# Sixth query chunk ahead of the third retention chunk, and the last retention chunk in two parts

## The chip, the cores and the metric

The kernel runs on the 8 cores of one Trainium2 chip. Each core has a tensor engine (PE; its weight loads are shown as PEld), a vector engine (DVE), a scalar engine (ACT), a general engine (POOL), a sync engine (SP) that here issues all transfers, and 16 DMA engines. Every engine takes its own instructions in program order and waits on semaphores for the others. The metric is the device time in microseconds of the slowest core. The cores don't exchange data during the run.

## What is computed

One step of a one-layer streaming encoder, on 1024 prompt rows and 32 sample rows with a past of 512.

```python
h = rms_norm(x, norm1)
z = h @ w_in              # q_r k_r v_r g_r (4 x 128 each), q_a k_a v_a (8 x 64 each), q_i, k_i, w_i
o_r, s_new = retention_chunkwise(rope(q_r), rope(k_r), v_r, s0, block)
y_r = silu(g_r) * group_norm(o_r) * gn_gain
scores = sum_h w_i[h] * relu(q_i[h] . k_i)          # indexer
keep = top_k(scores, min(256, L // 4))              # per query, of the admissible keys
y_a = softmax(q_a . k_a[keep]) @ v_a[keep]
x = x + concat(y_r, y_a) @ w_out
x = x + square(relu(rms_norm(x, norm2) @ w_up)) @ w_down
y = rms_norm(x, norm_final)
```

Outputs are y, the new attention keys and values, the indexer keys and the retention states.

## The kernel before

Each core owns 128 prompt rows and 4 sample rows. It projects queries for its own rows alone, but keys and values for all rows: seven tiles of other cores' rows (tiles 0 to 6), its own tile (tile 7) and the 32 sample rows (tile 8; tile 9 are its own 4 of them). There is no exchange; every core recomputes the keys it needs.

The input projection is cut into chunks of 256 columns of the weights, 1 MB each: Q0 to Q7 (queries: Q0, Q1 indexer, Q2, Q3 attention, Q4, Q5 retention, Q6, Q7 the gate), R0 to R3 (key and value of one retention head), A0 to A3 (keys and values of a pair of attention heads) and a small tail. So the sixth query chunk is Q5, the third retention chunk is R2 and the last is R3. `WEIGHTS` lists the chunks in the order of their loads; a chunk's place in it is its number. For fp32 accuracy a chunk is split in two parts: ACT copies the high part (item "split"), and POOL or DVE makes the low part by a subtraction (item "low", line 1143 on POOL and line 1629 on DVE); PE then makes 24 matmuls for a tile (line 1191). Chunks with a number below `SHARED` have their low part made wholly by one engine (POOL, after the tail chunk); from `SHARED` on DVE and POOL make half each (`low_blocks`). Sample rows go through a short product without a split ("sm", line 1238), from which a product picks rows (line 1203).

The order of all engines' work is one list, `timeline()`. `product(...)` appends a product of PE and moves a clock by one; `later(n, item)` appends an item once n more products are there. `chunk(kind, n, tiles)` appends the sample product and the tiles of a chunk, `queries(j)` the three products of a query chunk and later its rotation ("qr", on POOL for Q2 and above) and its transposes ("pt"). `attention(p)` places the steps of head pair p: four steps (two heads, prompt and sample) with scores ("qk", line 1356), masking on DVE (line 1709), exponential on ACT (line 1057), transposes of the probabilities ("tr"; ACT copies the high, DVE the low part), and products with the values ("pv", line 1386). `finish(h, k)` places the three steps of retention head h ("rf1" to "rf3"; DVE reads the result in line 1763 and the following ones), "rn" normalises all four heads (Sqrt on ACT, then DVE lines 1782 and 1787) and "gate" applies Silu on ACT (line 987). Every engine walks the same list and does what it has in each item, so the list sets the order on each engine.

The selection of the kept keys ("select", 0) is one long chain on DVE: counts over the scores (lines 1514 and 1555) with tiny instructions on a 128x2 state between them, then the marking (lines 1578 to 1591). It stands in the list behind the products of Q3; the first masked score of pair 0 needs it. After A3 come "mix" (transposes of the retention heads' outputs on PE), the output projection without pair 3 ("part", line 1447), which is interleaved with pair 3's attention, and then the output, up and down weights, streamed through twelve slots that lie over the buffers of the projection stage (`LATE_SLOTS`: slots 2, 3 lie over one half of `w_split`, slots 4, 5 over the other).

## Time and profile before

| | us |
|---|---|
| times of three runs | 577.97, 579.47 and 622.23 |
| median | 579.47 |
| the profiled execution, its own time | 577.36 |
| its span, slowest core (core 0) | 575.6 |
| PE busy | 500.4 (87% of the span) |
| PE weight loads busy | 452.0 (79%) |
| DVE busy | 286.1 (50%) |
| ACT busy | 222.3 (39%) |
| POOL busy | 223.5 (39%) |
| moved by DMA | 70.88 MB |

The profile comes from one execution, on the slowest of its cores. The span is the time from the first to the last instruction. Busy shares are means over stages with different limits: the projections and the selection fill the first 400 us, and the streamed weights of the output projection and the feed-forward layer the last 120 us. An engine's row in a timeline gives the start, the length, the line and what is written from what; a bracket at the end gives the engine's idle time just before and what ended it.

### The profile page before, as it was taken

The numbers are of one execution on the slowest core, as the hardware profiler recorded it, in microseconds if no ns is written. First come the engines' busy times: TensorE is split into PE (matmuls) and PEld (weight loads), VectorE is DVE, ScalarE is ACT, GpSimd is POOL, SyncE is SP. The second block draws the span as 40 slices with busy tenths as digits, with TensorE's granted clock in tenths as the row PEclk, the third lists the DMA queues.
The fourth block names the chain that finished last, engine by engine and source line by source line (L and its number), as shares of the span: only waits on it lengthen the run. The fifth ranks groups of instructions, "written<-read, shape, count | busy, mean of one in ns | idle before, by whom it ended". The sixth has DMA issues, their size and how long they took to land.

```text
span 575.5 us, 10444 instructions; the slowest of 8 cores (568.1 to 575.6 us)
## 1 busy us (share of the span) xinstructions
PE 500.4 (87%) x3927; PEld 452.0 (79%) x3927; DVE 286.1 (50%) x652; ACT 222.3 (39%) x547; POOL 223.5 (39%) x391
## 2 busy tenths in 40 slices
PE   2646988689889795999989999999798999999994
PEld 2344966489879694879868969999687999999994
DVE  1285578999999998544454343223435311100002
ACT  2637566444442522553657554324433211100002
POOL 0453153797996564747735544333300000000000
PEclk9967988789979998999999999999788899999997
DMA  8968311202120210221142120081297999996000
GB/s 240 293 184 265 115 31 46 75 1 83 29 85 2 92 56 0 74 79 42 28 143 78 34 95 0 1 234 52 76 313 252 296 303 337 339 306 205 2 1 38
DMA packets 20834, 70.88 MB, mean 123 GB/s; under 512 B 4232, under 2 KB 11272, under 8 KB 14128
## 3 DMA queue, kind: packets, MB, share of 16 engines
q1 hardware_dynamic: 20784, 70.21, 38.6%
q8 instruction: 32, 0.52, 0.4%
q14 instruction: 18, 0.15, 0.1%
HBM read 68.44 MB, written 1.76 MB: 122 GB/s over the span
## 4 chain that ended last, share of the span: by engine, by line
PE 58%; DVE 27%; issue 5%; ACT 5%; DMA 4%; POOL 1%; SPq 1%; ACTq 0%; DVEq 0%
PE psum L1182 20%; PE psum L1191 19%; DVE mask_bias L1514 6%; DVE mask_bias L1555 6%; PE psum L1210 3%; DMA idx_score<-in_xT_other 3%; PE psum L1356 2%; PE psum L1262 2%; DVE select_state L1558 2%; PE psum L1386 2%; PE psum L1447 2%; DVE select_state L1533 2%; PE psum L1336 1%; DVE x_split L1623 1%; PE psum L1238 1%
## 5 line engine op out<-in xcount | busy, mean ns | idle before, releaser
L1191 PE MATMUL psum<-w_split,x_split 128*128 128x256 f32 x1344 | 175.7, 289 | 0.4 <-ACT att_qT L909 0.4
L1191 PEld LDWEIGHTS psum<-w_split,x_split 128*128 128x128 f32 x1344 | 167.8, 195 | 2.6 <-ACT att_qT L909 1.4
L909 ACT ACTIVATE z_tiles<-psum,rms 128x256 f32<-128x256 f32 (+1 forms) x64 | 30.1, 471 | 93.8 <-PE psum L1191 87.3
L736 POOL TENSOR_TENSOR rope_tmp<-z_tiles,sin 128x64 f32<-128x64 f32 (+1 forms) x64 | 22.6, 353 | 94.5 <-ACT z_tiles L909 93.4
L1143 POOL TENSOR_TENSOR w_split<-w_raw,w_split 128x1024 fp32r<-128x1024 f32 (+1 forms) x13 | 47.1, 3622 | 31.2 <-ACT w_split L909 30.8
L1182 PE MATMUL psum<-h,w_late 128*128 128x132 f32 x512 | 59.1, 279 | 0.0
L1182 PEld LDWEIGHTS psum<-h,w_late 128*128 128x128 f32 x512 | 59.0, 193 | 0.0
L1182 PE MATMUL psum<-u,w_late 128*128 128x132 f32 x512 | 57.8, 276 | 0.0
L1182 PEld LDWEIGHTS psum<-u,w_late 128*128 128x128 f32 x512 | 57.7, 190 | 0.0
L1191 PE MATMUL psum<-w_split,own_split 128*128 128x256 f32 x336 | 48.3, 306 | 8.5 <-DVE w_split L1629 5.2
L1191 PEld LDWEIGHTS psum<-w_split,own_split 128*128 128x128 f32 x336 | 45.7, 211 | 9.9 <-issue 9.9
L738 POOL TENSOR_TENSOR z_tiles<-z_tiles,cos 128x128 f32<-128x128 f32 (+1 forms) x64 | 33.0, 516 | 5.0
L739 POOL TENSOR_TENSOR z_tiles<-z_tiles,rope_tmp 128x128 f32<-128x128 f32 (+1 forms) x64 | 32.2, 503 | 5.0
L1514 DVE TENSOR_SCALAR_CACHE_REDUCE mask_bias<-heads_out,select_state 128x1024 bf16<-128x1024 bf16 (+1 forms) x34 | 33.4, 1021 | 0.6
L1555 DVE TENSOR_SCALAR_CACHE_REDUCE mask_bias<-heads_out,select_state 128x1024 bf16<-128x1024 uint16 (+1 forms) x32 | 33.4, 1081 | 0.6
L1598 DVE SCALAR_TENSOR_TENSOR u_relu<-psum,rstd_mid 128x264 f32<-128x264 f32 x16 | 6.9, 432 | 46.2 <-PE psum L1182 45.8
L1826 DVE TENSOR_TENSOR x<-psum,x 128x264 f32<-128x264 f32 x4 | 1.7, 432 | 55.9 <-PE psum L1182 55.9
L1057 ACT ACTIVATE att_probs<-att_probs,att_low 128x1024 f32<-128x1024 f32 (+1 forms) x16 | 15.2, 949 | 34.5 <-DVE att_low L1709 34.5
L1723 DVE TENSOR_TENSOR att_pT<-psum,att_pT 128x512 fp32r<-128x512 f32 (+2 forms) x32 | 12.7, 416 | 28.7 <-ACT att_pT L909 28.6
L747 DVE TENSOR_TENSOR att_k_split<-z_tiles,att_k_split 128x128 fp32r<-128x128 f32 (+1 forms) x39 | 12.8, 329 | 26.5 <-ACT att_v_split L909 26.5
L909 ACT ACTIVATE w_split<-w_raw 128x2048 fp32r<-128x2048 f32 (+1 forms) x14 | 25.4, 1812 | 0.4 <-DMA w_raw<-in_w_chunks 0.4
L1356 PE MATMUL psum<-att_kT,att_qT 128*128 128x512 f32 (+2 forms) x64 | 16.9, 388 | 9.9 <-DVE att_low L1709 7.6
(225 smaller groups left out, 784.7 us busy)
## 6 DMA issues: line engine op xcount, KB each, us to landing
w_late<-in_w_chunks SPq DMA_DIRECT2D x36, 1024.0 KB, 9.6
w_raw<-in_w_chunks SPq DMA_DIRECT2D x15, 1024.0 KB, 5.8
x_in_more<-in_xT_other SPq DMA_DIRECT2D x5, 512.0 KB, 11.1
...
```

What stands on the lines that cost most here:

```text
L736: eng.tensor_tensor(b[:, :, 0, :], v[:, :, 1, :], tab(s[0], r, heads, half), ALU.mult)
L738: chain(eng.tensor_tensor(flat_d, flat_x, tab(c, r, 2 * heads, half), ALU.mult))
L739: return eng.tensor_tensor(dst, dst, tmp, ALU.add)
L909: return act.activation(out, in_, ACT.Copy, scale=scale)
L1057: act.activation(pr[0:M[k], n % 2, 0:WIDTH[k]], pr[0:M[k], n % 2, 0:WIDTH[k]], ACT.Exp, scale=-1.0, bias=low[0:M[k], n:n + 1], accum_out=d ...
L1143: pool.tensor_tensor(lo, raw(c)[:, k, 0:w], hi.bitcast(F32), ALU.subtract).then_inc(w_lo_pool, 1)
L1182: ins = pe.matmul(banks[:, b, 0:OWN], w[:, k, b * P:(b + 1) * P], moving(k), start=first and k == 0, stop=last and k == KT - 1)
L1191: ins = pe.matmul(ps[0:r, bank, 0:w], tile_split(t, a, k), halves[:, b, k, 0:w], start=q == 0, stop=q == len(passes) - 1)
L1210: return pe.transpose(out, src, ident[0:r, 0:r])
L1356: ins = pe.matmul(scores[0:M[k], a:b], qaT[:, part, 2 * p + h, QC[k]], kT[:, h, BASE[k] + a:BASE[k] + b], start=part == 0, stop=part == 1)
L1514: ins = dve.tensor_scalar(view(bias, k), view(upper, k), one(t, k).bitcast(F32), float(KMAX - TOPK[k]), op, ALU.add, accum_out=one(cnt, k))
L1555: ins = dve.tensor_scalar(view(bias, k), view(lower, k), one(low_thr, k), one(above, k), ALU.is_ge, ALU.add, accum_out=one(cnt, k))
```

## The change

The list of chunks gets a new order: Q5 comes right behind Q4 and ahead of R2, Q6 ahead of A1, and R3 ahead of A2. `SHARED`, from which on DVE makes half of a low part, moves from Q5 to Q6; Q5 and R2 are the chunks with numbers 9 and 10 and are now both made by POOL alone. R3's nine tiles are cut: tiles 7, 8 and 0 come between Q7 and A2, with pair 1's attention, and tiles 1 to 6 behind A2, with pair 2's, whose last steps reach into A3. The gate stands behind Q7 as before, but that is now ahead of R3's first tiles. The finishes of heads 2 and 3 and the normalisation come later in A3. The split buffers and two pairs of late slots are exchanged accordingly.

```diff
@@ -70,15 +70,15 @@
 N_CONST = _n
 
 
-WEIGHTS = [("Q", 0), ("Q", 1), ("R", 0), ("tail", 0), ("Q", 2), ("Q", 3), ("A", 0), ("R", 1), ("Q", 4), ("R", 2), ("Q", 5), ("A", 1),
-           ("Q", 6), ("Q", 7), ("A", 2), ("R", 3), ("A", 3)]
+WEIGHTS = [("Q", 0), ("Q", 1), ("R", 0), ("tail", 0), ("Q", 2), ("Q", 3), ("A", 0), ("R", 1), ("Q", 4), ("Q", 5), ("R", 2), ("Q", 6),
+           ("A", 1), ("Q", 7), ("R", 3), ("A", 2), ("A", 3)]
 WEIGHTS += [("O", j) for j in range(4)] + [("U", j) for j in range(16)] + [("D", j) for j in range(16)]
 CHUNK_NO = {w: c for c, w in enumerate(WEIGHTS)}
 FIRST_O = CHUNK_NO[("O", 0)]
 TAIL_CHUNK = CHUNK_NO[("tail", 0)]
 Q_COLS = [Q_I, Q_I + CW, Q_A, Q_A + CW, Q_R, Q_R + CW, G_R, G_R + CW]
 Q_KIND = "iiaarrgg"
-LATE_SLOTS = (0, 1, 2, 3, 4, 5, 6, 7, 8, 9, 10, 11)
+LATE_SLOTS = (0, 1, 4, 5, 2, 3, 6, 7, 8, 9, 10, 11)
 RAW = len(LATE_SLOTS)
 
 
@@ -96,7 +96,7 @@
 
     if c in WHOLE:
         return None
-    return c % 2 if c <= CHUNK_NO[("tail", 0)] or c == CHUNK_NO[("Q", 3)] else (c + 1) % 2
+    return c % 2 if c <= CHUNK_NO[("tail", 0)] or c in (CHUNK_NO[("Q", 3)], CHUNK_NO[("A", 3)]) else (c + 1) % 2
 
 
 def before_in(slot_of, c):
@@ -108,7 +108,7 @@
     return 16 * sum(1 for b in range(c + 1) if raw_slot(b) == raw_slot(c))
 
 
-SHARED = CHUNK_NO[("Q", 5)]
+SHARED = CHUNK_NO[("Q", 6)]
 
 
 def hi_count(c):
@@ -202,20 +202,18 @@
             if kind == "A" and 3 <= i < 3 + CACHED:
                 cache(n, 9 + i - 3)
 
-    def queries(j):
+    def queries(j, at=8):
         product(("sm", "Q", j))
         product(("Q", j, T_OWN))
         product(("Q", j, T_MINE))
         if Q_KIND[j] != "g":
             if Q_KIND[j] == "r":
-                at = 8 if j % 2 == 0 else 5
                 for k in range(2):
                     later(at + 2 * k, ("qr", j, k))
             else:
-                at = 0
                 tl.append(("qr", j))
             for k in range(2):
-                later(at + (4 if Q_KIND[j] == "r" else 3), ("pt", j, k))
+                later(at + 4 if Q_KIND[j] == "r" else 3, ("pt", j, k))
 
     def attention(p, start=0):
 
@@ -282,34 +280,35 @@
     chunk("A", 0)
     split_later(("Q", 4))
     chunk("R", 1)
+    split_later(("Q", 5))
+    queries(4)
     split_later(("R", 2))
-    queries(4)
-    split_later(("Q", 5))
+    queries(5, 9)
+    split_later(("Q", 6))
     chunk("R", 2, TILE_ORDER[:4])
     attention(0)
     chunk("R", 2, TILE_ORDER[4:])
     split_later(("A", 1), 1)
-    queries(5)
-    split_later(("Q", 6))
+    queries(6)
+    split_later(("Q", 7))
     finish(0, 5)
     chunk("A", 1)
-    split_later(("Q", 7), 1)
+    split_later(("R", 3), 1)
     attention(1)
-    queries(6)
-    split_later(("A", 2), 1)
     queries(7)
     tl.append(("gate",))
-    split_later(("R", 3))
+    split_later(("A", 2), 1)
+    chunk("R", 3, TILE_ORDER[:3])
     finish(1, 8)
     chunk("A", 2)
     split_later(("A", 3))
     attention(2)
-    chunk("R", 3)
+    chunk("R", 3, TILE_ORDER[3:])
     later(1, ("load", CHUNK_NO[("O", 1)]))
     later(2.5, ("load", CHUNK_NO[("O", 3)]))
-    finish(2, 2)
-    finish(3, 5)
-    later(7.5, ("rn",))
+    finish(2, 5)
+    finish(3, 7)
+    later(9.5, ("rn",))
     chunk("A", 3)
     attention(3)
     tl += [("x1",), ("load", FIRST_O + RAW - 1)]
@@ -796,7 +795,7 @@
                         sp.wait_ge(w_hi, hi_count(prev))
                     low_ready(sp, prev)
                     sp.wait_ge(product, raw_use(prev))
-                elif raw_slot(c) in (2, 3):
+                elif raw_slot(c) in (4, 5):
                     sp.wait_ge(product, last_use(CHUNK_NO[("R", 3)]))
                 elif c >= FIRST_O:
                     sp.wait_ge(product, last_use(CHUNK_NO[("A", 3)]))
```

What follows are pieces of the order on three engines. Lines of the changed kernel behind line 205 have numbers lower by one.

On POOL, from the low part of chunk number 9 on (`w_split`; `ret_own_kv` is the rotation of R2's tile 7), before:

```order
L1143 TENSOR_TENSOR w_split<-w_raw,w_split 128x2048
L736 TENSOR_TENSOR rope_tmp<-ret_own_kv,sin 128x64
L737 TENSOR_TENSOR rope_tmp<-ret_own_kv,sin 128x64
L738 TENSOR_TENSOR ret_own_kv<-ret_own_kv,cos 128x128
L739 TENSOR_TENSOR ret_own_kv<-ret_own_kv,rope_tmp 128x128
L1143 TENSOR_TENSOR w_split<-w_raw,w_split 128x1024
```

and now:

```order
L1142 TENSOR_TENSOR w_split<-w_raw,w_split 128x2048 x2
L735 TENSOR_TENSOR rope_tmp<-ret_own_kv,sin 128x64
L736 TENSOR_TENSOR rope_tmp<-ret_own_kv,sin 128x64
L737 TENSOR_TENSOR ret_own_kv<-ret_own_kv,cos 128x128
L738 TENSOR_TENSOR ret_own_kv<-ret_own_kv,rope_tmp 128x128
L1142 TENSOR_TENSOR w_split<-w_raw,w_split 128x1024
```

Before, one full low part (R2's) is followed by R2's first rotation and a half part of 1024 columns (Q5's). Now there are two full ones in a row (Q5's and R2's), and the half part behind the rotation is Q6's.

On ACT, around the gate (Silu on `gate`, with its table load; `att_probs` are the exponentials of pair 1's steps and `att_pT` the copies of transposed probabilities), before:

```order
L909 ACTIVATE small_groups<-psum 128x256
L909 ACTIVATE att_pT<-psum 128x512
L909 ACTIVATE w_split<-w_raw 128x2048
L909 ACTIVATE gate<-psum,rms 128x256
L909 ACTIVATE att_pT<-psum 128x512
L909 ACTIVATE gate<-psum,rms 4x256
L909 ACTIVATE heads_out<-psum 64x256
L909 ACTIVATE att_pT<-psum 128x512
L1057 ACTIVATE att_probs,att_den<-att_probs,att_low 4x544
L987 ACT_TABLE_LOAD
L987 ACTIVATE gate<-gate 128x512
L988 ACTIVATE gate<-gate 4x512
```

and now:

```order
L908 ACTIVATE att_kT<-psum 128x2x128
L1056 ACTIVATE att_probs,att_den<-att_probs,att_low 128x1024
L908 ACTIVATE gate<-psum,rms 4x256
L908 ACTIVATE att_kT<-psum 128x2x32
L1056 ACTIVATE att_probs,att_den<-att_probs,att_low 128x1024
L986 ACT_TABLE_LOAD
L986 ACTIVATE gate<-gate 128x512
L987 ACTIVATE gate<-gate 4x512
L908 ACTIVATE small_groups<-psum 128x256
L908 ACTIVATE att_pT<-psum 128x512
L908 ACTIVATE w_split<-w_raw 128x2048
```

The table load and the two Silu instructions stood behind the exponential of the third step (4x544); they now stand behind that of the second (128x1024), ahead of the first copy of transposed probabilities and of the next chunk's split.

On PE, between the third step of head 2 (lines 1426 and 1427, now 1425 and 1426) and the first step of head 3 (transposes of `ret_own_kv`) in A3, before:

```order
L1426 MATMUL psum<-ret_own_kv,att_probs 128x128
L1427 MATMUL psum<-att_probs,ret_qT 128x128
L1426 MATMUL psum<-ret_own_kv,att_probs 4x128
L1427 MATMUL psum<-ret_s,ret_qT 4x128
L1191 MATMUL psum<-w_split,x_split 128x256 x24
L1210 MATMUL psum<-consts,ret_own_kv 128x128
L1210 MATMUL psum<-consts,ret_own_kv 128x32
L1336 MATMUL psum<-ident_r,att_k_split 128x128 x2
L1191 MATMUL psum<-w_split,x_split 128x256 x24
```

and now:

```order
L1425 MATMUL psum<-ret_own_kv,att_probs 128x128
L1426 MATMUL psum<-att_probs,ret_qT 128x128
L1425 MATMUL psum<-ret_own_kv,att_probs 4x128
L1426 MATMUL psum<-ret_s,ret_qT 4x128
L1209 MATMUL psum<-consts,ret_own_kv 128x128
L1209 MATMUL psum<-consts,ret_own_kv 128x32
L1335 MATMUL psum<-ident_r,att_k_split 128x128 x4
L1190 MATMUL psum<-w_split,x_split 128x256 x24
```

Before, a tile product (24 matmuls of line 1191) stood between them. Now head 3's transposes follow directly, and the tile product comes behind them.

## Rows read from the trace of the kernel before

**Rows 1.** The table of cores: span and mean granted TensorE clock

```profile
core 0: 575.6 us, clock 0.932
```

**Rows 2.** Part 4 of the page: the chain that ended last, by engine

```profile
PE 58%; DVE 27%; issue 5%; ACT 5%; DMA 4%; POOL 1%; SPq 1%; ACTq 0%; DVEq 0%
```

**Rows 3.** Timeline of DVE, core 0: start us, length us, instruction, idle before

```profile
132.83 1.28 DVE L1514 TENSOR_SCALAR_CACHE_REDUCE mask_bias<-heads_out,select_state 128x1024 bf16<-128x1024 bf16 x1
...
134.84 2.43 DVE L1533 TENSOR_SCALAR select_state<-select_state 128x2 uint32<-128x2 f32 x1
...
202.28 0.17 DVE L1558 TENSOR_SCALAR select_state<-select_state 128x2 f32<-128x2 f32 x1
...
207.34 2.05 DVE L1558 TENSOR_SCALAR select_state<-select_state 128x2 f32<-128x2 f32 x1
...
226.64 1.22 DVE L1709 CUSTOM_DVE_ANT_0 att_probs<-psum,mask_bias 128x1024 f32<-128x1024 f32 x1
```

**Rows 4.** Waits of PE, core 0: us in total, times, longest us

```profile
PE psum L1356 <- DVE att_low L1709: 7.9, 3, 6.8
...
PE psum L1191 <- POOL w_split L1143: 3.3, 1, 3.3
```

**Rows 5.** Timeline of PE, core 0, 200 to 248 us

```profile
200.03 4.59 PE L1191 MATMUL psum<-w_split,own_split 128*128 128x256 f32 x24 [3.30 <-POOL w_split L1143]
...
218.09 3.02 PE L1191 MATMUL psum<-w_split,x_split 128*128 128x256 f32 x24
227.92 2.08 PE L1356 MATMUL psum<-att_kT,att_qT 128*128 128x512 f32 x4 [6.80 <-DVE att_low L1709]
...
238.44 1.07 PE L1238 MATMUL psum<-w_raw,x_sample_cols 128*32 128x256 f32 x16
...
241.56 3.08 PE L1191 MATMUL psum<-w_split,own_split 128*128 128x256 f32 x24
...
247.06 0.60 PE L1203 MATMUL psum<-small_groups,consts 128*4 128x256 f32 x2 [0.66 <-ACT gate L909]
```

**Rows 6.** Timeline of POOL, core 0: three low parts

```profile
132.69 4.56 POOL L1143 TENSOR_TENSOR w_split<-w_raw,w_split 128x2048 fp32r<-128x2048 f32 x1 [2.52 <-ACT w_split L909]
...
195.36 4.52 POOL L1143 TENSOR_TENSOR w_split<-w_raw,w_split 128x2048 fp32r<-128x2048 f32 x1 [2.38 <-ACT w_split L909]
...
206.97 2.40 POOL L1143 TENSOR_TENSOR w_split<-w_raw,w_split 128x1024 fp32r<-128x1024 f32 x1
```

**Rows 7.** Timeline of ACT, core 0: a split, then the gate

```profile
198.14 1.91 ACT L909 ACTIVATE w_split<-w_raw 128x2048 fp32r<-128x2048 f32 x1 [0.94 <-DMA w_raw<-in_w_chunks]
...
303.51 1.28 ACT L987 ACT_TABLE_LOAD   x1
...
305.34 0.61 ACT L988 ACTIVATE gate<-gate 4x512 f32<-4x512 f32 x1
```

**Rows 8.** Timeline of PE, core 0, pair 1's second value product

```profile
307.47 0.74 PE L1386 MATMUL psum<-att_pT,att_v_split 128*128 128x256 f32 x4 [1.33 <-DVE att_pT L1723]
```

**Rows 9.** Timeline of DVE, core 0: end of head 2, then the normalisation

```profile
387.92 0.29 DVE L1763 COPY heads_out<-psum 128x128 f32<-128x128 f32 x1 [2.68 <-PE psum L1427]
...
388.83 0.24 DVE L1767 BATCH_NORM_AGGREGATE ret_mv<-ret_bn 128x2 f32<-128x6 f32 x2
...
405.56 2.13 DVE L1782 TENSOR_SCALAR heads_out<-heads_out,ret_mv,ret_rs 128x128 f32<-128x128 f32 x8 [2.78 <-ACT ret_rs L1091]
407.72 1.28 DVE L1787 TENSOR_TENSOR heads_out<-heads_out,gate 128x512 f32<-128x512 f32 x2
```

**Rows 10.** Timeline of PE, core 0, the end of A3

```profile
406.82 0.62 PE L1203 MATMUL psum<-small_groups,consts 128*32 128x256 f32 x2
...
411.30 1.91 PE L1210 MATMUL psum<-consts,heads_out 128*128 128x128 f32 x8 [0.30 <-ACT z_tiles L909]
```

**Rows 11.** Windows, core 0: length, busy us per engine, PEclk, DMA share, GB/s

```profile
414.00:424.00 10.00, 9.24 (x39) 8.48 (x40) 2.40 (x8) 3.67 (x8) 0.00 (x0) 0.57 0.70 190
424.00:447.00 23.00, 20.96 (x165) 19.44 (x164) 11.99 (x41) 7.51 (x20) 0.00 (x0) 0.92 0.89 308
```

## The prediction

> **What bounds the kernel now.** I read the table of cores first. The slowest core spans 575.6 us [rows 1], the profiled execution took 577.36 us in all, so 1.8 us lie around the span. The median shown is 579.47 us, 2.1 us above that execution; I make the sum against 577.36 and add 0.5 at the end. On the chain that ended last PE has 58% and DVE 27% [rows 2]. The DVE share lies mostly in the selection of the keys, which ends just ahead of 226.6 us, when DVE starts the first masked score of attention pair 0 [rows 3]. PE works beside the selection as long as it has products that don't need it, and then stands. The waits on PE show two holes in this neighbourhood: 6.8 us for that first masked score and 3.3 us for a low half of a weight chunk that POOL makes [rows 4]. Behind 228 us PE is again the bound almost everywhere, so a microsecond of product taken from behind 228 us and put into a hole is a microsecond won, if the hole stays where it is.
>
> **Moving the sixth query chunk, the gain.** Its block on PE is the sample product at 238.44 us (about 1.0 until PE goes on), the own product at 241.56 us (3.08 long, 2.9 until the next row) and its two picked rows at 247.06 us (0.60): 4.5 us [rows 5]. These go ahead of the retention chunk R2. Before, PE waits until 200.03 us for R2's low half; afterwards the same wait stands before Q5's own product, because chunk number 9 is split in the same place. That product again takes 4.6 us, as here after a wait [rows 5], so it ends at 204.6; the picked rows and R2's sample product need 1.3, and R2 can start at 205.9, not at 200.03. From the end of its first tile to the end of the fifth full one PE took 204.62 to 221.11, 16.5 us [rows 5]; with 3.1 for the first, PE comes to the waiting score product at 225.5 us. With the score row at 227.92 unmoved that would shrink the hole from 6.8 to 2.4 us and give the whole 4.5 us.
>
> **The same move, the price on DVE.** The hole's end is DVE's, and DVE is held by POOL. When POOL makes a low half of 128x2048 (4.56 us from 132.69, 4.52 us from 195.36 [rows 6]), the small DVE instruction on the two-column selection state that starts meanwhile ends only with it: 2.43 us from 134.84 to 137.27, while POOL ended at 137.25; an unhindered one takes 0.17. The half-size piece (2.40 us from 206.97 [rows 6]) made one last 2.05 us. The count of 1024 columns at 132.83 ran beside POOL and took its 1.28 us [rows 3].
> The new order puts more of this inside the selection. Chunk 9 is Q5 and chunk 10 is R2, both whole on POOL since the sharing with DVE now begins at chunk 11 (Q6). So POOL makes 2048 columns at 195.36, again 2048 columns when ACT has the split ready (ACT's next split runs 198.14 to 200.05 [rows 7]), that is 200.1 to 204.7, and then 1024 columns of Q6 behind R2's first rotation, about 211.4 to 213.8. Before there were 2048 and 1024. The small DVE instruction at 202.28 [rows 3] is held until 204.7: 2.3 us. For Q6's half the chance of where a count stands decides; the count that starts near 210.0 covers about half: 1.3 us. The 1.9 us of the former half-size piece fall away (2.05 less 0.17). Net 1.7 us. The rotations of Q4 now run on POOL ahead of the selection's end, not behind it, 8 short instructions at least; I add 0.5 us. Together 2.2 us, with bounds of 0.4 (Q6's half wholly beside a count, 2.3 less 1.9) and 4.3 (it holds DVE 2.2, and the rotations 1.7).
> PE's waiting score product thus starts at about 230.1 us. PE is ready at 225.5, so it isn't late; 4.6 us of the hole remain. This part gives 2.2 minus 4.5, −2.3 us.
> The Trainium skill, SBUF — State Buffer, "Who interferes with whom", states that the port pair which VectorE and GpSimd share is an exclusive lock; under "SBUF: two separate sides" it counts DVE instructions with two SBUF inputs too. The held rows above agree for small ones; by the page DVE's two-input passes of the marking can be held as well, which would put the hole's end up to 3 us later and the kernel at about 583.5 us.
>
> **Last retention chunk in two parts, beside pair 1.** Pair 1 had Q6 and Q7 and the start of A2 as cover, and has now Q7, the first three tiles of R3 and the start of A2: until the fourth score product both have three full tiles, two or more picked rows and two sample products. What moves is the gate. Its Silu with the table load holds ACT from 303.51 to 305.95 [rows 7], behind the exponential of the third step; it cost PE the wait of 1.33 us at 307.47 [rows 8]. Now it stands before the first copy of transposed probabilities, with nothing but R3's first tile to cover it, and ACT's split of the next chunk behind it. I count its 2.44 us as exposed, less the 1.33 it cost: +1.1 us, bounds −1.3 (hidden now) and +2.4 (both).
>
> **Second part, beside pair 2.** Every step of pair 2 has a full tile or a sample product between itself and the next, before and after: 0. But the retention finishes come later and closer. Head 3's first step now follows head 2's third step directly, with no product between, and it waits until DVE has read head 2's output: from PE's last matmul there (DVE begins at 387.92) to the end of DVE's aggregate (388.83 plus 0.24), 1.15 us [rows 9]. PE was never idle there before: +1.2 us, bounds 0 and 1.2. And pair 2's last value product is followed in the same tile gap by a key transpose of pair 3 that uses its PSUM bank and so waits for DVE's reading; no row shows this adjacency; between nothing and the 1.15 of the like wait just named I take 0.5.
>
> **The end of A3.** Let T be the end of A3's last product, 407.44 us (406.82 plus 0.62) [rows 10]. The retention normalisation (a table load for Sqrt, then DVE 405.56 to 409.00 [rows 9]) was called two products before T and was done at T+1.6; PE's transposes of the mixed heads started at T+3.9, held by late copies [rows 10]. Now it is called behind the last product. Counting from T: ACT's copy of the last tile and DVE's reciprocals to about T+1.3, the table load 1.28 [rows 7], the roots 0.3, DVE 2.16 and 1.28 [rows 9]: T+6.4. The transposes start 2.6 us later than before relative to T, and the attention of pair 3 is queued behind them on PE. Bounds 1.3 (called right at T) and 3.9. DMA is no term: output weights and their waits keep their places relative to R3 and A3, only slots 2, 3 and 4, 5 change roles.
>
> **Sum.** 577.4 − 4.5 + 2.2 + 1.1 + 1.2 + 0.5 + 2.6 = 580.5 us; with 0.5 for the median, 581.0 us.
>
> **Rivals.**
> *The gain survives.* The hole's end hardly moves (0.4) and the normalisation and the gate are half hidden: 577.4 − 4.5 + 0.4 + 0.3 + 0.6 + 1.9 = 576.1, with any mix of these 573 to 578.5 us. For it: PE's idle time in the A3 stretch was already there before; against it: both small instructions that met a POOL piece were held [rows 3]. Chance 0.30.
> *The costs are larger than sized.* Selection +4.3, gate +2.4, end +3.9: 577.4 − 4.5 + 4.3 + 2.4 + 1.7 + 3.9 = 585.2, 583.5 to 590 us. The page's lock on two-input passes belongs here. Chance 0.20, of which 0.07 for the page's case alone.
> *The clock on the other side of 2%.* After PE's idle time at T the granted clock was 0.57 of full from 414 to 424 us, the lower level, and 0.92 from 424 to 447 [rows 11]. PE will now idle 6 us there, not 3 and bits. If the lower level lasted through all of pair 3's attention, the 21 us of busy PE there at 0.92 [rows 11], 19 us at full clock, could take 38: up to +17 on the 580.5. It decides once more than 10 us of that work runs at the lower level beyond what does now, which no stretch of this profile comes near. Chance 0.04.
> *Everything hides.* Both holes of the neighbourhood go (4.5 and the waits beside pair 1) and PE keeps full clock at T: below 568. Chance 0.02.
> The forecast, 578.5 to 583.5 us, has 0.44.
>
> **How the numbers follow.** The range of 573.5 to 587 us reaches over the first rival and into the second, and leaves out less than 2 in 10. A measurement of this kernel tells about 2% (11.6 us) from no change. Faster by over that 0.02, slower by over that 0.05, within it 0.93.
>
> **What would show it.** Right steps: two POOL pieces of 2048 columns back to back before 205 us; a small DVE instruction of more than 2 us near 202; the first masked score at 228 to 230 us, not 226.6; PE's wait before it 4 to 5 us; a wait of PE for DVE's copy or aggregate between the finishes of heads 2 and 3; the mix transposes over 6 us behind A3's last product; a wait of about 2 us at pair 1's first value product. Wrong: a first masked score at 226.6 (then the gain is whole), or one after 232; no longer wait at T; a 1.2 GHz stretch that goes beyond the start of pair 3's second head.

## The result

The changed kernel takes 604.18 us in the median of four runs (603.08 to 607.17), beside 579.80 for the kernel before (577.97 to 622.23 in the same four rounds). The ratio is 1.042 with a 95% interval of 1.034 to 1.050: slower, by far more than the forecast of 581.0 us and outside its range. The profiled execution took 603.21 us.

From here on, a *low pair* is a pair of neighbouring cores (0 and 1, 2 and 3, and so on) of which one takes over 588 us. Where a trace is there, the reason is a granted clock of 0.81 of full in the streamed stage, and it came to both cores of a pair, within 0.5 us of each other.

The table of cores of the changed kernel (answers to [rows 1], where the slowest core had 0.932):

```profile
core 0: 600.6 us, clock 0.901
...
core 3: 601.4 us, clock 0.890
```

Windows of the changed kernel on core 3 (columns as in [rows 11]; the last but two is the granted clock):

```profile
414.00:424.00 10.00, 6.46 (x26) 5.22 (x26) 4.53 (x15) 1.49 (x7) 0.00 (x0) 0.52 0.75 213
424.00:447.00 23.00, 21.46 (x172) 19.60 (x172) 11.45 (x36) 9.41 (x22) 0.00 (x0) 1.00 0.89 302
...
455.00:460.00 5.00, 5.00 (x40) 5.00 (x40) 1.71 (x3) 0.74 (x2) 0.00 (x0) 0.84 1.02 300
460.00:470.00 10.00, 10.00 (x76) 10.00 (x76) 0.87 (x2) 0.85 (x2) 0.00 (x0) 0.81 0.96 341
540.00:560.00 20.00, 20.00 (x150) 20.00 (x150) 0.49 (x2) 0.00 (x0) 0.00 (x0) 0.81 0.17 56
```

The same windows of the kernel before, core 0:

```profile
460.00:470.00 10.00, 10.00 (x91) 10.00 (x91) 1.30 (x3) 1.27 (x3) 0.00 (x0) 1.00 0.99 369
540.00:560.00 20.00, 20.00 (x180) 20.00 (x180) 0.43 (x1) 0.00 (x0) 0.00 (x0) 1.00 0.00 1
```

PE is busy without a gap in both, but makes 150 matmuls in 20 us rather than 180. The clock lies between the two levels of 1.2 and 2.4 GHz, falls at 456 us, 4 to 5 us behind the start of the first streamed product (451.28 us), and stays down to the end. All eight cores of this execution show it. Groups of PE, changed kernel, core 3, then before, core 0 (busy us, mean ns of one):

```profile
L1181 PE MATMUL psum<-u,w_late 128*128 128x132 f32 x512 | 69.5, 309 | 0.0
L1181 PE MATMUL psum<-h,w_late 128*128 128x132 f32 x512 | 69.1, 307 | 0.0
```

```profile
L1182 PE MATMUL psum<-h,w_late 128*128 128x132 f32 x512 | 59.1, 279 | 0.0
L1182 PE MATMUL psum<-u,w_late 128*128 128x132 f32 x512 | 57.8, 276 | 0.0
```

That is 138.6 − 116.9 = 21.7 us. Up to the stream the two kernels are close. PE of the changed kernel, core 3:

```profile
198.97 4.34 PE L1190 MATMUL psum<-w_split,own_split 128*128 128x256 f32 x24 [3.30 <-POOL w_split L1142]
...
228.87 1.91 PE L1355 MATMUL psum<-att_kT,att_qT 128*128 128x512 f32 x4 [4.66 <-DVE att_low L1708]
...
300.62 1.06 PE L1385 MATMUL psum<-att_pT,att_v_split 128*128 128x256 f32 x4 [2.20 <-DVE att_pT L1722]
...
400.27 0.47 PE L1209 MATMUL psum<-consts,ret_own_kv 128*128 128x128 f32 x2 [1.34 <-POOL z_tiles L738]
...
410.19 0.62 PE L1202 MATMUL psum<-small_groups,consts 128*32 128x256 f32 x2
...
416.76 2.44 PE L1209 MATMUL psum<-consts,heads_out 128*128 128x128 f32 x8 [5.48 <-DVE heads_out L1786]
...
451.28 3.94 PE L1181 MATMUL psum<-h,w_late 128*128 128x132 f32 x32
```

The stream starts at 451.28 us; before it was 447.66 on core 0. So of the 25.8 us between the two slowest cores' spans (601.4 and 575.6) 3.6 arise ahead of the stream and 22.2 in it. POOL and DVE of the changed kernel, core 3, answer to [rows 3] and [rows 6]:

```profile
194.30 9.04 POOL L1142 TENSOR_TENSOR w_split<-w_raw,w_split 128x2048 fp32r<-128x2048 f32 x2 [2.38 <-ACT w_split L908]
...
210.06 2.40 POOL L1142 TENSOR_TENSOR w_split<-w_raw,w_split 128x1024 fp32r<-128x1024 f32 x1
```

```profile
195.76 3.10 DVE L1557 TENSOR_SCALAR select_state<-select_state 128x2 f32<-128x2 f32 x1
198.89 4.47 DVE L1559 SCALAR_TENSOR_TENSOR select_state<-select_state 128x2 f32<-128x2 f32 x1
...
210.59 1.90 DVE L1557 TENSOR_SCALAR select_state<-select_state 128x2 f32<-128x2 f32 x1
...
227.59 1.22 DVE L1708 CUSTOM_DVE_ANT_0 att_probs<-psum,mask_bias 128x1024 f32<-128x1024 f32 x1
```

POOL's two full low parts run back to back, and the second holds a small DVE instruction for its whole 4.5 us.

### The profile page after: what moved, and what is told of

It is laid out like the page before. It is cut to its first block, busy times and chain, and to the rows that moved or that the text cites. A ratio compares the mean times of both kernels' runs of the same rounds, so it can differ in the third digit from the quotient of the medians.

```text
span 601.4 us, 10441 instructions; the slowest of 8 cores (598.3 to 601.4 us)
## 1 busy us (share of the span) xinstructions
PE 523.9 (87%) x3927; PEld 475.7 (79%) x3927; DVE 285.5 (47%) x651; ACT 222.8 (37%) x547; POOL 229.5 (38%) x391
## 4 chain that ended last, share of the span: by engine, by line
PE 59%; DVE 26%; issue 5%; ACT 4%; DMA 3%; POOL 1%; SPq 1%; ACTq 0%; DVEq 0%; POOLq 0%
PE psum L1181 23%; PE psum L1190 19%; DVE mask_bias L1513 6%; DVE mask_bias L1554 6%; PE psum L1209 3%; DMA idx_score<-in_xT_other 3%; PE psum L1385 2%; PE psum L1261 2%; PE psum L1355 2%; DVE select_state L1559 2%; DVE select_state L1532 2%; PE psum L1446 2%; DVE select_state L1557 1%; PE psum L1335 1%; DVE w_split L1628 1%
## 5 line engine op out<-in xcount | busy, mean ns | idle before, releaser
L1190 PE MATMUL psum<-w_split,x_split 128*128 128x256 f32 x1344 | 177.9, 292 | 0.4 <-ACT att_qT L908 0.4
L1190 PEld LDWEIGHTS psum<-w_split,x_split 128*128 128x128 f32 x1344 | 170.2, 198 | 2.1 <-ACT att_qT L908 1.4
L1181 PE MATMUL psum<-u,w_late 128*128 128x132 f32 x512 | 69.5, 309 | 0.0
L1181 PEld LDWEIGHTS psum<-u,w_late 128*128 128x128 f32 x512 | 69.4, 223 | 0.0
L1181 PE MATMUL psum<-h,w_late 128*128 128x132 f32 x512 | 69.1, 307 | 0.0
L1181 PEld LDWEIGHTS psum<-h,w_late 128*128 128x128 f32 x512 | 68.8, 220 | 0.1
L1142 POOL TENSOR_TENSOR w_split<-w_raw,w_split 128x2048 fp32r<-128x2048 f32 (+1 forms) x13 | 49.2, 3786 | 31.8 <-ACT w_split L908 31.5
L737 POOL TENSOR_TENSOR z_tiles<-z_tiles,cos 128x128 f32<-128x128 f32 (+1 forms) x64 | 32.5, 507 | 5.0
L1114 ACT ACTIVATE x_sq<-psum 128x768 f32<-128x768 f32 (+3 forms) x4 | 2.4, 588 | 70.5 <-PE psum L1209 70.5
L912 ACT ACTIVATE u<-u_relu 128x264 f32<-128x264 f32 x16 | 6.8, 424 | 57.4 <-DVE u_relu L1597 57.4
```

What stands on the lines that cost most here:

```text
L737: chain(eng.tensor_tensor(flat_d, flat_x, tab(c, r, 2 * heads, half), ALU.mult))
L1142: pool.tensor_tensor(lo, raw(c)[:, k, 0:w], hi.bitcast(F32), ALU.subtract).then_inc(w_lo_pool, 1)
L1181: ins = pe.matmul(banks[:, b, 0:OWN], w[:, k, b * P:(b + 1) * P], moving(k), start=first and k == 0, stop=last and k == KT - 1)
L1190: ins = pe.matmul(ps[0:r, bank, 0:w], tile_split(t, a, k), halves[:, b, k, 0:w], start=q == 0, stop=q == len(passes) - 1)
```

## The experiments

Five chips were used, called A to E here; the kernel before ran beside every group. Two numbers serve each kernel: the mean span of the cores that keep their clock (mean granted clock of 0.912 and more), which shows the schedule, and the share of low pairs. The first (below: its clean cores) is 571.3 to 572.3 us for the kernel before on every chip. The second differs from chip to chip, so it is compared within one. Some pairs are neither: their mean clock lies at 0.88 to 0.91 and their span under 588 us, for instance in 21 of the 68 pairs of the kernel before on chip D. In the four such pairs that have a trace, the 0.81 came far ahead of the stream, and this changes how the low pairs are to be read:

**When the 0.81 begins and ends.** It isn't bound to the stream. In six of the profiled executions (on chips C, D and E) eight pairs had it from 120 to 122 us on, beside the selection, and it ended by itself at 280 to 283 us. On core 0 of the kernel with the sixth query chunk alone moved (chip D), PE worked densely on both sides of that end:

```profile
118.00:121.00 3.00, 3.00 (x27) 3.00 (x27) 3.00 (x1) 0.47 (x1) 3.00 (x1) 1.00 0.00 0
...
270.00:280.00 10.00, 10.00 (x73) 9.32 (x72) 2.75 (x11) 4.12 (x15) 4.97 (x13) 0.81 0.09 26
282.00:290.00 8.00, 8.00 (x69) 7.44 (x68) 3.35 (x14) 3.74 (x14) 3.19 (x8) 1.00 0.19 38
```

Three pairs fell early in the streamed stage, at 425 to 427 us, and had the full clock back at 586 to 588 us, with PE still busy. Core 0 of the kernel with filler (chip B):

```profile
427.00:430.00 3.00, 3.00 (x24) 3.00 (x23) 1.60 (x4) 1.53 (x3) 0.00 (x0) 0.81 0.92 309
...
580.00:585.00 5.00, 5.00 (x40) 5.00 (x38) 0.00 (x0) 0.00 (x0) 0.00 (x0) 0.81 0.01 3
587.00:590.00 3.00, 3.00 (x29) 3.00 (x28) 0.00 (x0) 0.00 (x0) 0.00 (x0) 1.00 0.00 0
```

In each of these eleven pairs it lasted 158 to 162 us (apart from stretches at the lower level inside). So a fall at 456 us stays to the end because the kernel ends some 148 us later, and the theories below, which tie the 0.81 to the stream or to what stands just ahead of it, can at most say what makes it begin there.

**Chip A: the change and its parts.** Before: 1 of 56 pairs low, median 578.23 us.

> The changed kernel unaltered, once more. In its profile the granted clock of every core falls to 0.81 at about 456 us, with the first streamed weights, and stays there to the end; before it is 1.00 in that stage. Theory S (the schedule costs about 3 us as forecast, the other 22 us are that clock): a die whose mean clock is about 0.94 takes 576 to 582 us, one whose mean clock is about 0.90 takes 599 to 606 us, and the time is 603 to 607 us whenever one die is of the second kind. Rival W (the schedule itself loses over 15 us): no core of the changed kernel is under 590 us at any clock. On how often the low clock comes: if it is brought by chance and not by the change (theory C), at least one of the executions has both dies near 0.94 and 578 to 584 us, and the kernel before has some over 600 us; if it is brought by the change (theories A and B), every execution here has at least one die near 0.90 and the kernel before has none or one.

Measured: 603.19 us in the median, 584.50 to 634.56; 8 of 24 pairs low; clean cores 578.9 us. The one execution without a low pair took 584.50 us, 6.3 over the median before. Rival W falls, and theory S stands, by pairs rather than by dies, but with twice the cost of the schedule: 6 us rather than 3. That one execution has no low pair also contradicts theories A and B in their strict form (every execution low). The cores of this execution spread over 7 us:

```profile
core 0: 575.8 us, clock 0.943
core 1: 582.6 us, clock 0.927
```

> Only the first part of the change: the sixth query chunk ahead of the third retention chunk (and the seventh ahead of the second attention chunk); the last retention chunk in one part, the finishes and the normalisation where they were before. By the schedule alone -4.5 and +2.2, so 575 to 579 us beside about 580 for the kernel before. Theory A (the low clock of the streamed stage is brought by what stands just ahead of the stream, that is by the longer idle time of PE and the later attention of pair 3): the streamed stage stays at 1.00 and the kernel takes 575 to 579 us. Theory B (it is brought by the denser work of PE between 200 and 400 us): 0.81 in the streamed stage and 597 to 602 us. Theory C (chance): mixed, in the same share of executions as every other kernel here.

The edit, in short:

```diff
-("Q", 4), ("R", 2), ("Q", 5), ("A", 1), ("Q", 6), ("Q", 7), ("A", 2), ("R", 3), ("A", 3)
+("Q", 4), ("Q", 5), ("R", 2), ("Q", 6), ("A", 1), ("Q", 7), ("A", 2), ("R", 3), ("A", 3)
-SHARED = CHUNK_NO[("Q", 5)]
+SHARED = CHUNK_NO[("Q", 6)]
```

Measured: 581.44 us, ratio 1.007 [1.005, 1.009]; clean cores 575.8; 0 of 24 pairs low. A loss of 3 us where a gain of 2 was forecast. On core 2, DVE in the selection:

```profile
192.16 4.14 DVE L1556 TENSOR_SCALAR select_state<-select_state 128x2 f32<-128x2 f32 x1
196.34 4.49 DVE L1558 SCALAR_TENSOR_TENSOR select_state<-select_state 128x2 f32<-128x2 f32 x1
...
208.06 2.12 DVE L1556 TENSOR_SCALAR select_state<-select_state 128x2 f32<-128x2 f32 x1
```

From the product of chunk number 9 to the waiting score this core takes 32.5 us (196.42 to 228.96, with a hole of 7.05), where the kernel before took 27.9 on core 0 [rows 5]: on such a core the hole did not shrink at all. Small instructions were held 8.4 us in sum on the mean of the eight cores, against 5.2 before. On four of the eight cores there was no hole left (0.4 us), and PE alone was the bound up to the score.

> Only the second part of the change: the last retention chunk in two parts beside pairs 1 and 2, the gate ahead of its first part, the finishes of heads 2 and 3 and the normalisation later; the sixth query chunk where it was before. By the schedule alone +1.1 +1.2 +0.5 +2.6 = +5.4, so 583 to 587 us. Theory A: 0.81 in the streamed stage and 604 to 610 us. Theory B: 1.00 in it and 583 to 587 us. Theory C: mixed. On a die whose clock stays up in the streamed stage 579 to 585 us by all of them.

```diff
+    split_later(("R", 3), 1)
     queries(7)
     tl.append(("gate",))
-    split_later(("R", 3))
+    split_later(("A", 2), 1)
+    chunk("R", 3, TILE_ORDER[:3])
     ...
     attention(2)
-    chunk("R", 3)
+    chunk("R", 3, TILE_ORDER[3:])
-    finish(2, 2); finish(3, 5); later(7.5, ("rn",))
+    finish(2, 5); finish(3, 7); later(9.5, ("rn",))
```

Measured: ratio 1.014 [1.010, 1.017] where no pair was low, clean cores 579.2 us, 3 of 24 pairs low. The forecast of +5.4 is borne out and more (+7.8). PE's largest new wait is in pair 1, ahead of its last value product: 3.05 us on six of the cores, 2.60 on two. On core 5 it ends at 312.90 us, and the clock was at the lower level from 309 us, ahead of that wait, to 319. The changed kernel doesn't have this wait, so the two parts don't add up: +4.4 and +7.8 on clean cores, and +7.5 for both together. Theory A asked for 604 to 610 us; half of the executions had a low pair, half had none.

> The kernel before with three numbers of the change alone: the finish of head 2 at 5 products rather than 2, of head 3 at 7 rather than 5, the normalisation at 9.5 rather than 7.5. By the schedule alone +2.6 for the later normalisation and 0 to 1.2 for head 3 behind head 2, so 581 to 584 us, with the transposes of the mixed heads 6 us behind the last product of the projections and not 3.9. Theory A, if the longer idle time there is what brings the low clock of the streamed stage: 0.81 in it and 602 to 606 us. Theory B: 1.00 and 581 to 584 us. Theory C: mixed.

Measured: ratio 1.005 [1.002, 1.007] where no pair was low, clean cores 573.9 us (+2.5), 8 of 36 pairs low, in 6 of 9 executions. The transposes started 5.95 us behind the last product. The size of the step was right. Its cores show the pairs; in one execution:

```profile
core 0: 579.6 us, clock 0.923
core 1: 569.8 us, clock 0.939
core 2: 597.1 us, clock 0.892
core 3: 596.3 us, clock 0.895
```

**Chip B: the end of the projections, and what POOL holds.** Before: 12 of 44 pairs low.

> The changed kernel with the finishes of heads 2 and 3 at 4 and 6 products and the normalisation at 8.5 (5, 7 and 9.5 in the changed kernel, 2, 5 and 7.5 before). The normalisation is called one product earlier, so the transposes of the mixed heads should start 4 to 5 us behind the last product of the projections rather than 5.95. Theory A (the wait of over 5 us there, with which all cores of this and of the late-finish kernel enter the rest in step, brings the low clock of the streamed stage): the clock of 0.81 becomes rare, at most 2 of 6 executions, and the time is 579 to 585 us. Rival D (it is the later place of everything else in the changed kernel): it stays in 4 or more of 6 executions, 599 to 610 us.

Measured: 603.39 to 612.54 us, 17 of 32 pairs low, clean cores 579.7 us. PE still waited 3.4 us there after a first wait of 1.7, and the transposes started 5.6 us behind the last product, only 0.3 us earlier. All eight executions had a low pair, which is rival D's sign; with so small a shift it says little against theory A. The numbers of the kernel before could not be used in the changed one: pair 2's probabilities and the retention finish share a buffer, so the later finishes belong to the second part of the change.

> The changed kernel with 36 matmuls of 128x256 added that compute nothing that is used. They stand in PE's idle time of 5.5 us ahead of the transposes of the mixed heads (about 0.125 us each at full clock, 4.5 us in all), so PE isn't idle there. They should cost no time of their own. The clock of 0.5 between about 412 and 424 us, which takes about 3.2 us of work from PE in the changed kernel, should be gone: 3 us faster on every core where nothing else limits, so 575 to 579 us on such cores and 580 to 582 us for the slowest. Theory A with idleness as its cause: the 0.81 of the streamed stage becomes rare too, the time is 579 to 583 us. Rival E (how the cores enter the stream matters, not whether PE idled at the end of the projections): 0.81 in most executions, 597 to 605 us.

```diff
                     pe.wait_ge(z_read, len(TILE_USES))
+                    for _ in range(36):
+                        pe.matmul(ps[:, 0, 0:2 * OWN], ident_r[:, :], qaT[:, 0, 0:2, :]..., start=True, stop=True)
                     pe.wait_ge(y_ret, 2)
```

Measured: clean cores 577.5 us, 1.4 less than the changed kernel on chip A and 2.2 less than the kernel of the last paragraph on the same chip; 12 of 32 pairs low. On core 3 the clock stays up where it was 0.52 in the changed kernel:

```profile
414.00:424.00 10.00, 8.25 (x59) 7.08 (x58) 5.47 (x17) 3.44 (x10) 0.00 (x0) 1.00 0.86 334
```

So idle time at the end of the projections isn't needed for low pairs, as rival E says; in this execution one pair fell to 0.81 at 427 us already, with the output projection's products.

> The kernel before with POOL's low part of a weight chunk made by instructions of 512 columns (four for a full one, two for a half) rather than one of 2048 or 1024. In the profiles small DVE instructions of the selection that start beside such a piece end only with it; on the eight cores of the kernel before they are held 5.2 us in sum between 178 us and the first masked score. Theory H (the hold lasts as long as the POOL instruction): with short pieces no hold is over 1.2 us, the sum falls to 2 to 3 us, the first masked score comes 2 to 3 us earlier on the cores that have a hole on PE there, and the kernel takes 575 to 578 us beside 578 to 579. Rival (DVE is held until POOL has no work left, however it is cut): the holds stay at 3 to 4.5 us and the time the same.

```diff
-                    hi, lo = (split(c)[:, a, k, 0:w] for a in range(2))
-                    pool.tensor_tensor(lo, raw(c)[:, k, 0:w], hi.bitcast(F32), ALU.subtract).then_inc(w_lo_pool, 1)
+                    for q in range(k.start, k.stop, 2):
+                        hi, lo = (split(c)[:, a, q:q + 2, 0:w] for a in range(2))
+                        ins = pool.tensor_tensor(lo, raw(c)[:, q:q + 2, 0:w], hi.bitcast(F32), ALU.subtract)
+                    ins.then_inc(w_lo_pool, 1)
```

Measured: the small instructions' holds sum to 2.2 us, none over 1.26, as theory H says; but clean cores take 575.8 us, 4.3 more than before, 11 of 32 pairs are low, and the first masked score comes no earlier (at 225 to 229 us on seven of the cores). DVE's two-input passes, 1.3 us each before, meet the pieces now, and POOL's half part takes 5.39 us rather than 2.40. DVE, then POOL, core 1:

```profile
208.25 2.14 DVE L1582 SCALAR_TENSOR_TENSOR heads_out<-heads_out,select_state 128x1024 f32<-128x1024 f32 x1
210.43 2.19 DVE L1583 SCALAR_TENSOR_TENSOR heads_out<-idx_score,select_state,heads_out 128x1024 f32<-128x1024 f32 x1
```

```profile
206.15 5.39 POOL L1144 TENSOR_TENSOR w_split<-w_raw,w_split 128x512 fp32r<-128x512 f32 x2
```

> The kernel with the sixth query chunk alone moved ahead, with the same short pieces on POOL. There the holds sum to 8.4 us on the mean of the cores, with one of 4.5 us that comes from the second of two full pieces back to back. Theory H: the sum falls to 3 to 4 us, the first masked score comes 3 to 5 us earlier on the cores with a hole, and the time falls from 581.4 by 1 to 4 us; not by more, since on the cores without a hole PE itself is the bound up to the score. Rival: holds and time unchanged, 581 us.

Measured: holds 3.3 us rather than 8.4, clean cores 578.6 rather than 575.8 us, 12 of 24 pairs low. Theory H's gain is missed in the same way.

**Chip C: why freeing DVE loses.** Before: 11 of 68 pairs low, median 578.60 us.

> The kernel before with only POOL's full low parts (2048 columns) cut in pieces of 512; the shared half parts stay whole. With all parts cut, DVE ended the selection about 9 us earlier (its last step before pair 0 at 214 to 215 us rather than 224 to 226), but POOL's half part and the key rotations behind it ran beside DVE's two-input passes (5.4 us rather than 2.4), and PE waited 5.2 us for a rotated key. Theory L (the lock goes both ways, and what is held moves from DVE to POOL): with the half part whole, POOL is through before those passes; the selection ends at 216 to 219 us, PE's hole ahead of the waiting score is under 1 us on all cores, and undisturbed cores take 568 to 571 us on the mean (571.4 before), the slowest 572 to 576. Rival: the wait for the rotated key stays, mean 575 to 577 us as with all parts cut.

Measured: ratio 1.006 [1.003, 1.008], clean cores 574.9 us, 9 of 48 pairs low. The rival holds. PE, DVE and POOL on core 0:

```profile
220.32 0.80 PE L1328 MATMUL psum<-z_tiles,ret_k_weighted 128*128 128x128 f32 x2 [5.26 <-ACT ret_k_weighted L909]
```

```profile
217.76 1.23 DVE L1633 TENSOR_TENSOR w_split<-w_raw,w_split 128x1024 fp32r<-128x1024 f32 x1
227.44 1.22 DVE L1713 CUSTOM_DVE_ANT_0 att_probs<-psum,mask_bias 128x1024 f32<-128x1024 f32 x1 [8.45 <-PE psum L1360]
```

```profile
211.13 2.30 POOL L737 TENSOR_TENSOR rope_tmp<-ret_own_kv,sin 32x64 f32<-32x64 f32 x1
```

DVE has ended the selection and its half of a low part at 219.0 us and then waits 8.45 us for PE. PE waits for a rotated key: POOL's rotations of 0.3 to 0.5 us each now meet DVE's marking passes, and one takes 2.30 us. DVE holds POOL here, and the hole has only moved. The kernel before has such a meeting too (one rotation takes 2.32 us from 219.30 us on core 0), but there PE has nothing to wait for in it.

> The changed kernel with the same cut of the full low parts alone. Its two full parts back to back held DVE 7.6 to 8.1 us in sum (5.2 and less before). Theory L: no hold over 1.2 us is left from them, the first masked score comes 3 to 6 us earlier on the cores with a hole, and the slowest undisturbed core falls by 1 to 4 us from 582; the mean falls by 0 to 2 from 578.9, because most cores have no hole there and PE is their bound. Rival: the same wait for rotated keys as with all parts cut, mean 580 to 584 us.

Measured: 606.46 us and more, 18 of 24 pairs low, clean cores 579.9 us (12 of them): the rival again.

> The changed kernel with the gate (table load and two Silu) behind the first three tiles of the last retention chunk, so behind the exponential of the third step as in the kernel before. By the forecast the earlier gate costs 1.1 us (bounds -1.3 and 2.4): undisturbed cores should take 577.8 us on the mean rather than 578.9, and the waits of PE ahead of pair 1's value products 1.2, 0.4 and 1.3 us rather than 2.2, 0.6 and 0.5. Rival: the gate's place makes no difference, or the later place is worse: 578.9 us or more. How often the clock of the streamed stage is low should be as for the changed kernel.

```diff
-    tl.append(("gate",))
     split_later(("A", 2), 1)
     chunk("R", 3, TILE_ORDER[:3])
+    tl.append(("gate",))
```

Measured: clean cores 576.6 us (14 of them) beside 578.9 on chip A; 14 of 24 pairs low. PE's wait of 2.20 us ahead of pair 1's first value product was gone on all eight cores of the profiled execution; the second product's wait was 1.13 us, as on those cores of the changed kernel that keep their clock there, and the last 0.47. No core was below full clock from 296 to 324 us, where four of eight were in the execution of the changed kernel without a low pair. So the early gate cost 2.3 us on clean cores, the wait and the clock behind it together, where 1.1 were forecast.

> The changed kernel with twelve 4x4 matmuls that compute nothing used ahead of each of the streamed products 1 to 6, about 1 us each, 6 us in all, so that PE's work isn't dense in the first 30 us of the stream. Theory F (the 0.81 comes when both cores of a pair enter the dense stream at full clock in step, as in nearly all traces so far in which their clocks rose within 1 us of each other, and is decided in the first 5 us of it): the pairs of cores with 0.81 fall from 8 of 24 to 2 of 24 or fewer, and the time is 587 to 591 us on the undisturbed executions. Rival G (it comes with the dense stream whenever that starts): as many pairs, with the fall behind the last gap, at about 485 us.

Measured: clean cores 583.9 us, 16 of 28 pairs low (over 599 us here). The clock of core 0 had fallen at 456.5 us; the first gap stood at 458.5. This says nothing against theory F.

**Chip D: shares once more, and filler before.** Before: 12 of 68 pairs low, median 589.12 us.

> The kernel before with 20 matmuls of 128x264 added that compute nothing that is used, in PE's idle time of 2.95 us behind the last product of the projections. In the profile of the kernel before the clock is at 0.5 for 10 to 14 us after that idle time, which takes 4.6 to 6.0 us of work from PE on every core; the same kind of filler in the changed kernel took the mean of the undisturbed cores from 578.9 to 577.5 us where 3.2 us were to be had. Theory: the clock stays up there, the undisturbed cores take 567 to 569.5 us on the mean rather than 571.4, the kernel 573 to 576 us. Rival: the time is lost again before the stream (PE waits for a transfer or for the attention's vector work), mean 571 us. The share of low-clock pairs should be about that of the kernel before.

The filler is that of the kernel above, 20 matmuls ahead of the first key transpose behind the last product. Measured: ratio 0.995 [0.991, 0.9997], clean cores 570.5 us (572.3 for the kernel before on this chip), 17 of 48 pairs low. On clean cores it gains 1.8 us, not 3 to 4: the filler itself took 4.23 us and pushed the transposes from 3.9 to 6.4 us behind the last product. On clean cores it is the only kernel here that is faster than the kernel before, and by far less than 2%. Its share of low pairs is 35%, though, beside 18% for the kernel before, and its median over all executions is 598.70 us beside 589.12: with the low clock counted in, no gain is shown.

> The changed kernel unaltered, for the share of low-clock pairs beside the others of this call. Undisturbed cores 578 to 579 us on the mean. Theory A: clearly more pairs at 0.81 than the kernel before has here (twice as many or more in share). Theory C (chance and chip alone): the same share.

Measured: 604.10 to 611.20 us, 19 of 24 pairs low, over four times the share of the kernel before, as theory A says.

> The sixth query chunk early and nothing else, once more. Undisturbed cores 575.8 us on the mean, the slowest about 581. Theory A: a share of low-clock pairs no higher than the kernel before's. Rival: as high as the changed kernel's, and the 0 of 24 was chance.

Measured: 14 of 32 pairs low, 583.21 to 613.07 us. Here the share is more than double that of the kernel before, where on chip A it was 0 of 24; by executions it is 6 of 8 beside 8 of 17. What the query chunk alone does to the share is thus not settled, and theory A, which had it unchanged, isn't borne out on this chip.

> The kernel before with the later finishes and normalisation, once more. Undisturbed cores 573.9 us on the mean. Theory A: a share of low-clock pairs as high as the changed kernel's. Rival: no higher than the kernel before's.

Measured: 12 of 24 pairs low, at least one in each of six executions, median 603.15 us, clean cores 574.8. The ratio of 1.039 [1.033, 1.045] sets executions with low pairs against ones without, so it is no verdict on the schedule. The later finishes, three numbers of the second part, raise the share on both chips (A: 22% beside 2%; D: 50% beside 18%), and the whole change has the highest.

**Chip E: the start of the stream.** Before: 18 of 44 pairs low.

> The changed kernel with twelve tiny matmuls (128x4, computing nothing used) ahead of each output product, of the sum of squares and of both halves of the first four streamed products, 13 gaps of 0.74 us, 9.6 us in all, the first four before any streamed product. Theory F (decided by dense work of both cores of a pair in the first 5 us at full clock): the share of pairs with a core over 590 us falls to a third of the changed kernel's or less. Theory G (it comes with the dense stream whenever that starts): about the same share, with the fall after the last gap, at about 475 us. Cores that keep their clock take 587 to 589 us on the mean, so a low-clock core about 610.

```diff
+                    for _ in range(12):
+                        pe.matmul(pair_banks(n)[0:4, 0, 0:4], xm[:, 0, 0:4], xm[:, 0, 0:4], start=True, stop=True)
                     for b in range(2):
                         ins = pe.matmul(pair_banks(n)[:, b, 0:OWN], raw(CHUNK_NO[item])[:, KT - 1, ...
```

Measured: 11 of 32 pairs low (over 599 us) beside 24 of 24 for the changed kernel, clean cores 591.6 us. The share falls to a third, as theory F says, but where the clock falls it does so 9 to 10 us behind the last gap (478.5 us), as G says. Core 6:

```profile
470.00:480.00 10.00, 10.00 (x157) 9.36 (x156) 0.87 (x2) 0.85 (x2) 0.00 (x0) 1.00 0.63 221
480.00:485.00 5.00, 5.00 (x47) 5.00 (x46) 0.51 (x2) 0.42 (x1) 0.00 (x0) 1.00 0.54 175
490.00:500.00 10.00, 10.00 (x77) 10.00 (x76) 0.87 (x2) 0.84 (x2) 0.00 (x0) 0.81 0.75 256
```

The gaps cost more (591.6 beside some 579 us on clean cores) than the rarer low clock gave back: 613.99 us beside 609.51.

> The changed kernel unaltered, the control for the kernel with gaps on the same chip. Cores that keep their clock take 578 to 579 us on the mean, low-clock cores 599 to 608. From the other chips 33 to 79% of the pairs should be low, against 2 to 27% for the kernel before.

Measured: 607.25 to 621.91 us, 24 of 24 pairs low.

Over all chips the kernel before had 54 of 280 pairs low (19%) and the changed one 63 of 88 (72%), in 21 of its 22 executions at least one; one low pair is enough to set the kernel's time. These sums mix chips; within one the changed kernel had 33% beside 2 (A), 79 beside 18 (D) and 100 beside 41 (E).

## Why the prediction was wrong

**The step that failed for the time** is what the sum takes for the clock of the streamed stage: it puts the low clock there at nothing, without a reason. The rival on the clock was sized for pair 3's attention alone, "up to +17", with a chance of 0.04, and there the clock was back at 424 us as forecast (0.52 from 414 to 424, 1.00 behind). [rows 11] end at 447 us, where the stream begins; it was taken at full clock, as the one profiled execution had it. The runs showed 0.81 there in 72% of the changed kernel's pairs, worth 22 us. A sign was at hand: one of the three times before was 622.23 us, 43 above the others, and no step of the prediction asked what a run of that kind looks like and what the change does to its frequency.

The Trainium skill, TensorE: Matmul & The Clock Gate, Part 1, tells of a peak-current limiter that takes the whole die to 13/16 of TensorE's clock when three of its cores run dense matmuls, and holds it while the load lasts. The level of 0.81 agrees with the runs. The whole die doesn't: it came by pairs, with cores 0 and 1 of one die at full clock beside 2 and 3. Nor does the end: wherever it ended inside the kernel it did so after 158 to 162 us, with PE's products as dense behind that moment as ahead of it.

**What makes it more frequent** is only partly settled. Shown: the whole change raises the share on three chips, and the later finishes and normalisation alone raise it on two. Idle time at the end of the projections isn't needed for it, and gaps ahead of the first streamed products lower it on chip E from 100% to 34%. The query chunk alone had 0% on chip A and 44% on chip D, beside 2% and 18% before. Associated: over all executions the spans of the two cores of a low pair differ by 1.4 us in the median, those of another pair by 3.4. In the profiled ones, without the kernel whose gaps begin ahead of the stream and without the three pairs that fell at 425 to 427 us, by windows of half a microsecond, 17 of 22 pairs whose clocks rose ahead of the stream within 1.5 us of each other fell to 0.81 behind it, and 10 of 51 others. A pair or two changes sides with how the rise is read. This would fit that being in step helps; the 10 others show that it isn't needed, and no run set the step by itself. So it stays a conjecture, and why the change makes the fall more frequent stays open.

**The schedule** was forecast at +3.1 and cost 6.3 us by the one execution without a low pair, 7.5 by the mean of the clean cores. In the profiled execution +3.6 came out up to the stream, close to the forecast, but by errors that cancel: on core 1 of the execution without a low pair it is 8.0. That agreement was luck. Step by step, for the slowest core of the execution without a low pair (582.6, core 1 on chip A) beside [rows 1]:

- *POOL's order on DVE, +2.2.* Named rightly, mis-sized: +4.6 (chunk 9's product to the waiting score 32.5 us, before 27.9). The prediction took the second full part to start at 200.1 us, from ACT's split [rows 7], and a small instruction to come 2.2 us into it. It starts right behind the first instead, and holds such an instruction for 4.5 us, 4.3 more than an unhindered one takes, rather than 2.3; Q6's half costs 2.0 rather than 1.3. The first full part held one as well, but it did so before too (4.42 us at 195.49 on core 0, now 4.42 at 194.76), so that is no difference.
- *PE's side of the same move, −4.5.* Right for this core: PE is ready for the score 25.5 us behind the start of chunk 9's product, as the sum has it, and then waits 7.04 us:

```profile
231.83 2.07 PE L1355 MATMUL psum<-att_kT,att_qT 128*128 128x512 f32 x4 [7.04 <-DVE att_low L1708]
```

  But the hole isn't the same on all cores. In the kernel before it was 6.5 to 6.8 us on four of them, 4.6 on two and 0.4 on two. Where it is 0.4, PE is the bound up to the score and the moved block is paid there in full (28.3 us rather than 23.7) for what is saved behind it.
- *DVE's marking passes,* which by the Trainium skill, SBUF — State Buffer, "Who interferes with whom", could be held as well, weren't: no piece of POOL met them in this order. Where the pieces were cut they did meet and both stretched (DVE's two-input passes 2.14 and 2.19 us rather than 1.3), so that rule of the Trainium skill agrees with the runs.
- *Pair 1, +1.1.* The wait of about 2 us at the first value product came (2.20 us, then 0.59 and 0.47, in place of 1.17, 0.36 and 1.33), but the three together grew by 0.4 us only. Not in the sum: the clock can go to its lower level behind such a wait. On that core it was 0.66 from 304 to 314 us, and 0.58 from 254 to 258 behind a wait of 1.16 us in pair 0, where core 0 of the kernel before had 1.00:

```profile
254.00:258.00 4.00, 4.00 (x32) 1.86 (x30) 1.91 (x8) 1.61 (x6) 1.23 (x1) 0.58 0.02 4
258.00:304.00 46.00, 42.75 (x349) 37.80 (x348) 16.81 (x53) 24.85 (x70) 20.99 (x38) 1.00 0.25 89
304.00:314.00 10.00, 8.44 (x42) 6.60 (x43) 4.97 (x10) 6.42 (x10) 6.35 (x9) 0.66 0.00 0
```

  That is 4.00 × 0.42 + 8.44 × 0.34 = 4.5 us of work lost, and the largest missing term of the schedule. Such a fall doesn't come on every core: all eight cores of this execution have the wait of 2.20 us, and four of them kept the full clock behind it. Core 0:

```profile
304.00:314.00 10.00, 9.53 (x87) 7.88 (x86) 4.88 (x16) 5.51 (x12) 5.29 (x13) 1.00 0.01 2
```

- *Pair 2 and head 3, +1.2 and +0.5.* 1.33 and 0.54 us; right in size, and the first in its cause. The profile names POOL's rotation as the releaser, but in the program head 3's first step waits for the rotations of its own and the sample tile, done long before, and for DVE's aggregate of head 2, which ends at 404.48 us, 0.14 before PE starts:

```profile
404.24 0.24 DVE L1766 BATCH_NORM_AGGREGATE ret_mv<-ret_bn 128x2 f32<-128x6 f32 x2
```

- *The end of A3, +2.6.* The transposes came 5.95 us behind the last product rather than 6.4, so +2.1. But the stretch behind it was shorter than before (34.5 us from the transposes to the stream rather than 36.4), which gave 1.9 back; 1.4 of that is clock (4.50 × 0.27 + 27.86 × 0.11 = 4.3 us of work lost from 414 to 455 us, before 9.24 × 0.43 + 20.96 × 0.08 = 5.7 from 414 to 447 [rows 11]).

Together these are some 7 us (4.6 − 4.5 + 0.4 + 4.5 + 1.3 + 0.5 + 2.1 − 1.9), where the core's span is 7.0 us longer and its stream starts 8.0 us later than before.

Of the rivals, "the gain survives" fell, since the hole's end moved by 4.6 and not 0.4. "The costs are larger" has the time of the execution without a low pair in its range (584.50 us) and the selection's term nearly right, +4.3 where 4.6 came; its +3.9 at the end of A3 did not come, and the clock's 4.5 us stand in its place.
